# A written order of ticks for a step of a two-layer recurrent decoder trunk, on eight cores

## The edit

The two phases of a step become one list of 240 ticks, written out in `ORDER` for each of three engines (the three lists are alike). Threads that a step lacks are left out of the list. In it, 34 of the 44 `gu` ticks stand before the last `ci` tick, and 10 behind it, among the first ticks of `norm`, `cp`, `b2` and `out`; the first `dh` tick comes behind the last `gu` tick, and the `a2` ticks begin later than before. The groups of the modulation vector (`ada`) are put in evenly over the whole step. The order in which weights are loaded follows the list. What each tick does is unchanged.

```diff
 TICKS = {"ab": 14, "ci": 17, "scan": 47, "h2": 9, "gu": 4 * HM, "fin": 8,
          "a2": 10, "b2": 28, "cp": 6, "out": 22, "norm": 11, "dh": 24}
-WINDOW = {"h2": (0.0, 0.1), "gu": (0.06, 1.0), "fin": (0.0, 0.45), "norm": (0.0, 0.5), "cp": (0.0, 0.3),
-          "out": (0.08, 1.0), "a2": (0.0, 0.7)}
-ADA_GROUPS = {(0, 1): 16, (0, 2): 8, (1, 1): 16, (1, 2): 8, (2, 1): 20, (2, 2): 12}
+
+ORDER = {
+    "PE": (
+        "scan ci scan h2 ci scan fin h2*2 ab h2*2 scan h2*3 fin ab scan gu h2 ab scan gu ab fin scan gu ab gu "
+        "ab scan gu scan fin gu scan ab gu scan gu scan gu fin gu*2 ab scan gu ci scan gu fin ab scan ci scan "
+        "ci scan gu*2 fin scan gu ci scan gu scan gu scan fin ab gu scan gu scan ci gu scan gu scan*3 ci scan "
+        "gu ab scan*2 ab scan ci scan ci scan gu scan gu scan gu scan*2 ci scan*2 gu*2 scan gu scan ci ab "
+        "scan*2 gu ci scan ab scan ci gu ci gu scan gu*2 scan ci*2 norm cp gu b2 gu cp b2 cp b2 gu*2 out*2 "
+        "gu*2 norm b2 cp gu b2 gu*2 norm gu norm out norm dh b2 out dh cp dh norm b2 norm dh*2 out dh b2 norm "
+        "dh out dh a2 dh out b2 dh*3 b2 dh b2 norm out norm a2 out dh b2 a2 out b2 dh*4 b2 out norm a2 dh b2 "
+        "a2 b2 out b2 dh out a2*2 b2*3 out b2 a2 b2 out a2 b2*2 a2 dh cp out b2*2 out b2 dh*3 out b2 out*4"),
...
+ADA_GROUPS = {0: 24, 1: 24, 2: 32}
...
-def plan(s, ph):
+def plan(s):
 
     out = {}
-    if ph == 1:
-        if s < NS:
-            out["ab"] = out["ci"] = (s,)
-        if 1 <= s <= NS:
-            out["scan"] = (s - 1,)
-        if 2 <= s <= NS + 1:
-            out["h2"] = (s - 2,)
-        if 3 <= s <= NS + 2:
-            out["gu"] = ((s - 3) // 2, (s - 3) % 2)
-        if s % 2 and s >= NQ + 5 and s <= NS + 1:
-            out["fin"] = ((s - 5) // 2,)
-    else:
-        if s < NS:
-            out["a2"] = out["b2"] = out["cp"] = (s,)
-        if 1 <= s <= NS:
-            out["out"] = (s - 1,)
-        if s + 1 < NS:
-            out["norm"] = (s + 1,)
-        if 3 <= s <= NS + 2:
-            out["dh"] = ((s - 3) // 2, (s - 3) % 2)
-    if (s, ph) in ADA_GROUPS:
-        out["ada"] = (s, ph)
+    if s < NS:
+        for name in ("ab", "ci", "a2", "b2", "cp"):
+            out[name] = (s,)
+    if 1 <= s <= NS:
+        out["scan"] = out["out"] = (s - 1,)
+    if s + 1 < NS:
+        out["norm"] = (s + 1,)
+    if 2 <= s <= NS + 1:
+        out["h2"] = (s - 2,)
+    if 3 <= s <= NS + 2:
+        out["gu"] = out["dh"] = ((s - 3) // 2, (s - 3) % 2)
+    if s % 2 and s >= NQ + 5 and s <= NS + 1:
+        out["fin"] = ((s - 5) // 2,)
+    if s in ADA_GROUPS:
+        out["ada"] = (s,)
     return out
 
 
 def ticks_of(name, arg):
-    return ADA_GROUPS[arg] if name == "ada" else TICKS[name]
-
-
-def merged(threads):
-
-    keyed = []
-    for name, arg in threads.items():
-        a, b = WINDOW.get(name, (0.0, 1.0))
-        k = ticks_of(name, arg)
-        keyed += [(a + (b - a) * (i + 0.5) / k, name) for i in range(k)]
-    return [name for _, name in sorted(keyed, key=lambda x: x[0])]
-
-
-def weave(threads, running):
-    for n in merged(threads):
+    return ADA_GROUPS[arg[0]] if name == "ada" else TICKS[name]
+
+
+def merged(threads, engine):
+
+    names = []
+    for word in ORDER[engine].split():
+        name, _, k = word.partition("*")
+        if name in threads:
+            names += [name] * int(k or 1)
+    groups = ADA_GROUPS[threads["ada"][0]] if "ada" in threads else 0
+    at = [len(names) * i // groups for i in range(groups)]
+    for i in reversed(at):
+        names.insert(i, "ada")
+    return names
+
+
+def weave(threads, running, engine):
+    for n in merged(threads, engine):
         assert next(running[n], "end") != "end", n
     for n, g in running.items():
         assert next(g, "end") == "end", n
...
-        for ph in (1, 2):
-            threads = plan(s, ph)
-            seen = dict.fromkeys(threads, 0)
-            for name in merged(threads):
-                t, a = seen[name], threads[name]
-                seen[name] += 1
-                if name in ("ab", "ci"):
-                    for ch in {"ab": AB_PROJ, "ci": CI_PROJ}[name].get(t, ()):
-                        stream.append((s, ph, s // NTB, ch, ("in", s, ch)))
-                elif name == "out":
-                    for f in OUT_PROJ.get(t, ()):
-                        stream.append((s, ph, a[0] // NTB, C_OUT + f, ("out", a[0], f)))
-                elif name == "gu" and t % 2 == 0:
-                    q, hf = a
-                    m, g = hf * HM + t // 4, t // 2 % 2
-                    stream.append((s, ph, q // (NQ // L), C_GU + 2 * m + g, ("gu", q, m, g)))
-                elif name == "dh":
-                    q, hf = a
-                    first, end = (t // 3 * HM + x for x in D_PART[t % 3])
-                    for j in range((first + 7) // 8, (end + 7) // 8):
-                        stream.append((s, ph, q // (NQ // L), C_D + hf * NDS + j, ("dh", q, hf, j)))
+        threads = plan(s)
+        seen = dict.fromkeys(threads, 0)
+        names = merged(threads, "PE")
+        for i, name in enumerate(names):
+            t, a, part = seen[name], threads[name], i / len(names)
+            seen[name] += 1
+            if name in ("ab", "ci"):
+                for ch in {"ab": AB_PROJ, "ci": CI_PROJ}[name].get(t, ()):
+                    stream.append((s, s // NTB, ch, ("in", s, ch), part))
+            elif name == "out":
+                for f in OUT_PROJ.get(t, ()):
+                    stream.append((s, a[0] // NTB, C_OUT + f, ("out", a[0], f), part))
+            elif name == "gu" and t % 2 == 0:
+                q, hf = a
+                m, g = hf * HM + t // 4, t // 2 % 2
+                stream.append((s, q // (NQ // L), C_GU + 2 * m + g, ("gu", q, m, g), part))
+            elif name == "dh":
+                q, hf = a
+                first, end = (t // 3 * HM + x for x in D_PART[t % 3])
+                for j in range((first + 7) // 8, (end + 7) // 8):
+                    stream.append((s, q // (NQ // L), C_D + hf * NDS + j, ("dh", q, hf, j), part))
     return stream
 
 
...
     def tensor_program(eng):
         pe = HeldPe(eng)
@@ -877,8 +902,7 @@
         for _ in pe_norm(pe, 0):
             pass
         for s in range(NS + 3):
-            pe_run(pe, s, 1)
-            pe_run(pe, s, 2)
+            pe_run(pe, s)
         pe.flush()
 
...
         n = 0
         for s in range(NS + 3):
-            for ph in (1, 2):
-                count = sum(1 for x in STREAM if x[:2] == (s, ph))
-                groups = ADA_GROUPS.get((s, ph), 0)
-                given = 0
-                for i in range(max(count, 49)):
-                    while given < groups and given * count <= i * groups:
-                        ada_load()
-                        given += 1
-                    if ph == 1:
-                        x_traffic(s, i)
-                    if i < count:
-                        if not first_use(n):
-                            free_slot(sp, n)
-                            first = FIRST[STREAM[n][2], STREAM[n][3]]
-                            sp.wait_ge(*st_w[first % NWB].of(first))
-                            sp.dma_start(out=WBF[n % NWB][:], in_=wbf_d[STREAM[n][2], STREAM[n][3]]).then_inc(*ld_w[n % NWB].up(n))
-                        store_first(n - STORE_LAG)
-                        n += 1
-                if (s, ph) == (NTB - 1, 2):
-                    sp.wait_ge(*a_pe.of("i", s))
-                    sp.wait_ge(*c_pe.of("a", s))
-                    small(1)
-                if (s, ph) == (NTB + 1, 1):
-                    sp.wait_ge(*e_pe.of("gate", NTB - 1))
-                    sp.dma_start(out=GUP[:], in_=gup_d[1]).then_inc(*ld_gup.up(1))
+            count = sum(1 for x in STREAM if x[0] == s)
+            groups = ADA_GROUPS.get(s, 0)
+            given = 0
+            for i in range(max(count, 49)):
+                while given < groups and (i >= count or given <= groups * STREAM[n][4]):
+                    ada_load()
+                    given += 1
+                x_traffic(s, i)
+                if i < count:
+                    if not first_use(n):
+                        free_slot(sp, n)
+                        first = FIRST[STREAM[n][1], STREAM[n][2]]
+                        sp.wait_ge(*st_w[first % NWB].of(first))
+                        sp.dma_start(out=WBF[n % NWB][:], in_=wbf_d[STREAM[n][1], STREAM[n][2]]).then_inc(*ld_w[n % NWB].up(n))
+                    store_first(n - STORE_LAG)
+                    n += 1
+            if s == NTB - 1:
+                sp.wait_ge(*a_pe.of("i", s))
+                sp.wait_ge(*c_pe.of("a", s))
+                small(1)
+            if s == NTB:
+                sp.wait_ge(*e_pe.of("gate", NTB - 1))
+                sp.dma_start(out=GUP[:], in_=gup_d[1]).then_inc(*ld_gup.up(1))
```

(52 more changed lines are left out.)

## The computation

```python
for l in range(2):                                   # x is 2048 x 1024 for each of 8 sequences
    mod = (silu(c) @ ada_w[l] + ada_b[l])            # six shifts, scales and gates
    h = rmsnorm(x, norm1_g[l]) * (1 + sc1) + sh1
    p = h @ w_in[l]                                  # 1024 -> 3456
    ya = rglru_mixer(...)                            # group a: conv, gates, linear scan
    yb = hgrn2_mixer(...)                            # group b: chunks of 64, state 64 x 64 a head
    yc = rwkv7_mixer(...)                            # group c: delta rule, state 64 x 64 a head
    x = x + g1 * ((concat[ya, yb, yc] * mix_beta[l]) @ w_out[l])
    h = rmsnorm(x, norm2_g[l]) * (1 + sc2) + sh2
    x = x + g2 * ((silu(h @ w_gate[l]) * (h @ w_up[l])) @ w_down[l])   # d_ff 2816
return rmsnorm(x, final_g)
```

## Baseline

| what | value |
|---|---|
| median of 3 runs | 2769.6 us (2763.26, 2769.60, 2994.86) |
| the profiled execution | 2768.15 us, span of its slowest core 2766.6 us |
| spans of the 8 cores | 2742.9 to 2766.6 us |
| TensorE busy | 2263.8 us (82%), mean granted clock 0.907 |
| VectorE busy | 1587.6 us (57%) |
| ScalarE busy | 1160.6 us (42%) |
| share of the chain that ended last | PE 60%, DVE 18%, ACT 9%, DMA 7% |
| DMA | 478.56 MB, mean 173 GB/s |

### One profiled run, no edit

One profiled execution on the slowest core, in us unless ns is written; L12 is line 12 of the kernel. 1 busy time (PEld: TensorE's weight loads), 2 busy tenths in 40 slices (PEclk: granted clock), 3 DMA queues, 4 the chain that ended last, 5 costly groups with the idle time before them and its releaser, 6 DMA issues.

```text
span 2766.6 us, 59890 instructions; the slowest of 8 cores (2742.9 to 2766.6 us)
## 1 busy us (share of the span) xinstructions
PE 2263.8 (82%) x23669; PEld 1426.2 (52%) x24008; DVE 1587.6 (57%) x3216; ACT 1160.6 (42%) x2581; POOL 107.7 (4%) x213
## 2 busy tenths in 40 slices
PE   1647665888979897987979897989979897988988
PEld 1335444546556564555546564655546564555533
DVE  4376758555465656554465656556475656656433
ACT  1243525443543544453453545444453545443211
POOL 1100000101100000001000000110100000000000
PEclk7667767999989999998999999999999999999999
DMA  9966546878867353749747553988957352654463
GB/s 251 251 189 187 172 156 201 207 184 213 208 157 210 99 171 102 203 126 216 185 119 221 137 172 96 227 220 200 224 148 208 98 175 79 197 147 122 126 202 111
DMA packets 270454, 478.56 MB, mean 173 GB/s; under 512 B 25184, under 2 KB 76256, under 8 KB 270176
## 3 DMA queue, kind: packets, MB, share of 16 engines
q1 hardware_dynamic: 191168, 371.41, 44.0%
q0 software_dynamic: 29088, 52.97, 12.8%
q10 hardware_dynamic: 49920, 50.33, 6.2%
HBM read 441.06 MB, written 86.51 MB: 191 GB/s over the span
## 4 chain that ended last, share of the span: by engine, by line
PE 60%; DVE 18%; ACT 9%; DMA 7%; issue 4%; SPq 1%; ACTq 0%; DVEq 0%; POOL 0%; POOLq 0%
PE PS L107 60%; DVE RX L87 4%; DMA wbf<-wbf 3%; DVE FFN L90 2%; DVE NST L90 2%; ACT E L79 2%; DMA FFN<-ada_w 2%; ACT NSQ L79 1%; DVE RX L96 1%; DVE YC L87 1%; DMA xmid<-XO 1%; ACT RY L79 1%; DVE P L90 1%; ACT H L79 1%; ACT L79 1%
## 5 line engine op out<-in xcount | busy, mean ns | idle before, releaser
L107 PE MATMUL PS<-H,wbf 128*128 128x512 bf16 x2574 | 656.6, 383 | 58.0 <-ACT H L79 22.5
L107 PE MATMUL PS<-HBF,wbf 128*128 128x256 bf16 x3456 | 453.9, 288 | 82.0 <-ACT HBF L79 35.8
L107 PEld LDWEIGHTS PS<-HBF,wbf 128*128 128x128 bf16 x3456 | 340.8, 103 | 167.9 <-issue 44.6
L107 PEld LDWEIGHTS PS<-H,wbf 128*128 128x128 bf16 x2816 | 246.2, 98 | 271.7 <-issue 44.1
L107 PE MATMUL PS<-FFN,wbf 128*128 128x512 bf16 x1311 | 357.1, 406 | 30.5 <-DVE FFN L87 23.1
L107 PEld LDWEIGHTS PS<-FFN,wbf 128*128 128x128 bf16 x1408 | 141.6, 104 | 182.9 <-issue 63.7
L107 PEld LDWEIGHTS PS<-RX 64*64 64x64 bf16 x6144 | 128.5, 113 | 189.4 <-DVE RX L87 100.6
L87 DVE TENSOR_TENSOR FFN<-SG,PS 128x512 bf16<-128x512 f32 x176 | 120.1, 682 | 182.3 <-PE PS L107 167.7
L107 PE MATMUL PS<-RX 64*64 64x64 bf16 (+1 forms) x6144 | 163.2, 197 | 72.4 <-DVE RX L87 64.9
L82 ACT CAST RX<-PS 128x384 bf16<-128x384 f32 (+1 forms) x160 | 71.6, 447 | 347.6 <-PE PS L107 347.6
L79 ACT ACTIVATE SG<-PS 128x512 f32<-128x512 f32 x176 | 105.7, 600 | 221.7 <-PE PS L107 221.7
(11 more groups left out here) (205 smaller groups left out, 3716.9 us busy)
## 6 DMA issues: line engine op xcount, KB each, us to landing
wbf<-wbf SPq DMA_DIRECT2D x1088, 256.0 KB, 4.4
wbf<-wts POOLq DMA_DIRECT2D x202, 256.0 KB, 7.7
FFN<-ada_w SPq DMA_DIRECT2D x96, 512.0 KB, 6.4
xmid<-XO ACTq DMA_DIRECT2D x16, 1024.0 KB, 7.5
FFN<-xmid SPq DMA_DIRECT2D x64, 256.0 KB, 5.1
XN<-xT ACTq DMA_DIRECT2D x8, 1024.0 KB, 8.3
XO<-xT ACTq DMA_DIRECT2D x8, 1024.0 KB, 8.2
xend<-FFN SPq DMA_DIRECT2D x32, 256.0 KB, 5.4
```

Of the source, the lines that this page charges most:

```text
L107: return self.on(self.eng.matmul(*a, **k))
```

## Expected

TensorE was taken to bound steady steps, except behind the border (ScalarE, then VectorE). 9.5 + 3 - 1.7 = 10.8 us a step, cut to 8, over 13 steps: 104 us off 2769.6, so 2665 us, range 2585 to 2755.

## Measured

Change in run time: -8.8%.

The changed kernel takes 2527.02 us (median of 4 runs, 2518.32 to 2822.20) beside 2766.43 us for the kernel before: a ratio of 0.9122, 95% interval 0.9087 to 0.9157. That is 239 us less, where 104 were forecast. The profiled execution has a span of 2528.1 us on its slowest core; the cores lie between 2483.0 and 2528.1 us.

A forecast was written before the change was run, and what follows sets the result against it.

The forecast's parts named there:

- What bounds the kernel: Steady steps: TensorE sets the pace, except just behind the phase border, where ScalarE, then VectorE, are full; TensorE idles 12.3 us.
- The move: 10 gate and up ticks go behind the border: 9.5 us of independent TensorE work into 12.3 us of idle time.
- less 1.7: Behind the border: 2.5 more VectorE products at 682 ns fall into the stretch VectorE bounds, costing 1.7 us a step.
- a quarter off: Ahead of the border: the scan loses cover and its small matmuls already wait for VectorE; 10.8 us cut to 8.
- The order: At the border: a2 ticks and some of norm leave, easing ScalarE and VectorE; no row prices it, nothing added.
- The clock: Behind the border: 11.2 us of TensorE busy time at clock 0.78 and 0.68 shrink by about 3 us a step.
- The steps: Whole kernel: a step takes 152 us; 13 of 19 steps have all threads, so 8 us each gives 104 us.
- The other side: Full steps: bunched dependent ticks make in-order engines wait; 13 steps lose 65 us, about 2835 us; chance 0.08 for slower by over 2%.

## Review

### Why the prediction was wrong

The prediction had the place and the sign right and less than half of the size: 2665 us forecast with a floor of 2585, 2527.02 measured. The main cause of the gain is the new order of the ticks behind the phase border. It alone, with the ten gate and up ticks put back ahead of the border, took the kernel to 2603.78 us, ratio 0.9417. The move of the ten ticks, on which the forecast was built, took it alone to 0.9825, 1 to 2% below the same program with every thread spread evenly (the even list, 0.9917); on top of the new order it brought the last 77 us.

- **What bounds the kernel.** The forecast said TensorE sets the pace, except for some 37 us behind the border, where ScalarE and then VectorE are full and TensorE idles for 12.3 us at a falling clock. As a place this held: in the same stretch after the change TensorE is busy for 36.6 of 37.6 us and not 25.3, and an even order ahead of the border cost 9 us of 2527 in all, intervals overlapping (2.0 us in a steady step, won back in the first three steps).
- **The move: 9.5 us of work into idle time, plus 3 for the clock, less 1.7, a quarter off, 8 us a step.** Measured: 4.1 us a step with everything else even (157.3 to 153.2), 5.4 on top of the new order. The term failed behind the border and not ahead of it. Ahead, 8.0 of the 9.5 us went, so at most 1.5 us of cover was lost there, where the quarter had taken off 2.7. The reason given for that quarter was a misreading: the 72.4 us of idle time ahead of the small matmuls were taken for the scan's. By shape, 60.4 of them stand ahead of the 64x32 products, which are b2's, behind the border; the scan's are 64x64:

```profile
L107 PE MATMUL PS<-RX 64*64 64x64 bf16 x5376 | 137.9, 198 | 12.0 <-DVE RX L87 6.3 <-ACT RX L82 2.8 <-DVE RX L99 2.3
...
L107 PE MATMUL PS<-RX 64*64 64x32 bf16 x768 | 25.4, 189 | 60.4 <-DVE RX L87 58.7
```

Behind, the part grew by 3.9 us where it should have shrunk. TensorE's 12.3 us were not free room: they were waits of dependent products in an in-order queue, and in the even order work put beside them leaves most of the waits where they are (idle 16.9 us a step without the move, 15.5 with it). The moved products also need ScalarE and VectorE in the stretch that these two fill. VectorE's share had been counted (1.7 us), ScalarE's had not: 52 table loads more at 1283 ns, 66.8 us in all, about 5 us in each full step. No run tells how much of the 3.9 us the table loads are. The Trainium skill, "ScalarE: Activation LUTs", section "What ACT_TABLE_LOAD costs", gives 1283 ns for the load, and the trace agrees. The same section adds a drain of about 1380 ns for each switch; here the next activation starts some 10 ns after the load (with b2 spread evenly, a load from 1122.69 for 1.28 us and the activation at 1123.98), so it was not paid.
- **The order: named, but without a price.** The forecast said that a2 and some of norm leave the border, that this eases the two engines, and that no row prices it, and then put it into the sum as nothing. This is the step that failed. The order behind the border was worth 12.5 us a step, some two thirds of the 17.9 us between the even list and the change. Nor was it the relief that the forecast had named: with a2 put back a step is only 1.8 us longer, and in the stretch behind the border VectorE is busy for 30.8 us (32.0 before) and ScalarE for 31.3 (26.5 before). What changed is what stands ahead of what in the queues of the three engines. Rows for it were at hand: the waits of the kernel before sum up to 51.6 us for b2's results, 47.6 for the group norm's and 34.6 for b2's operands in twelve steps, 11 us a step, waits that the new order took away and the move alone mostly did not. That 11 is so near to 12.5 is in part luck: with the order alone 4.7 us a step of another wait came (for the squares of a norm), TensorE's idle time fell by 8.2 us a step, and the rest is busy time that got shorter. No single thread carries the gain: with b2 put back to even places the kernel took 2588.58 us (62 more), with a2 put back 2553.76 (27 more); put into the even order with the ten ticks moved, b2's places alone gave nothing that could be told from noise, and those of b2, a2 and out together 3.8%. The remaining 2.7%, with norm and cp, was not taken apart.
- **The clock.** Three microseconds a step were forecast for the clock staying up. TensorE's busy time fell by 6.2 us a step between the even list and the change (140.4 to 134.2, from 1684.60 and 1610.52 us in twelve steps, both with full records), while the mean granted clock of the steps rose from 0.95 to 0.98. The matmuls are the same, and those that got shorter stand behind the border; the down products and the output projection, in the even list and then after the change:

```profile
L107 PE MATMUL PS<-FFN,wbf 128*128 128x512 bf16 x1408 | 377.8, 408 | 32.0 <-DVE FFN L87 23.1
L107 PE MATMUL PS<-YAB,wbf 128*128 128x256 bf16 x640 | 107.0, 306 | 1.3 <-DVE YCC L90 1.3
```

```profile
L107 PE MATMUL PS<-FFN,wbf 128*128 128x512 bf16 x1408 | 329.5, 383 | 15.2 <-DVE FFN L90 11.1
L107 PE MATMUL PS<-YAB,wbf 128*128 128x256 bf16 x640 | 95.2, 281 | 8.1 <-DMA wbf<-wbf 4.1
```

So the term was right in kind and about half of the size: it was worked out for 19.6 us of one step alone. That the clock is all of the 6.2 us was not shown by a run of its own. In the stretch behind the border the clock had been at 0.78 and 0.68 after TensorE had been idle in gaps of 1.7 to 2.4 us; after the change the one gap there is 0.96 us and the clock stays at 1.00. The Trainium skill, "TensorE: Matmul & The Clock Gate", section "Part 1: The HAM clock gate", names idling as what throttles the clock and 1.2 and 2.4 GHz as its two levels; the trace agrees.
- **The steps.** The sum was made on a step of 152 us. The mean of twelve is 156.8; 208 of the 239 us come from them. Thirteen steps were counted as having all threads; the last of them has no `norm`. Another 23 us come from a part that the forecast left out, the modulation groups and loads spread over whole steps: with that alone the kernel was at 0.9917, and its fourth step began 41 us earlier.
- **The other side.** It was feared that bunched dependent ticks would treble TensorE's waits for VectorE, for about 2835 us. Bunches are there (`scan*3`, `b2*3`, `out*4`), but the idle time ahead of the small matmuls, mostly b2's and not the scan's as the fear had it, fell from 72.4 to 28.6 us. One wait grew: a block's store goes out from ScalarE's queue as the next step begins, and the load that follows it there waits for it. ScalarE waited so for 16.1 us in 3 cases before; in the twelve steps of the kernel after:

```profile
ACT G L79 <- DMA xmid<-XO: 80.8, 8, 19.3
```

TensorE loses 30.3 us to this on the slowest core (6 waits for the copy of E, which stands behind it) and 14.9 us on core 2. With the down ticks spread evenly over the last three quarters, the ScalarE wait fell to 15.7 us in 2 cases and the kernel took 2500.99 us. The two go together in these runs; that the one is the cause of the other was not tested by itself, and what makes the store slower is open.

### What to carry to other kernels

Idle time of an engine that runs in order is not simply room that other work can fill: ask first which dependent instruction stands at its end, and whether the engine that feeds it has older, less urgent work in its queue. Take the waits of one steady stretch, summed by who released them, as a first size of what an order can win, and split a group by shape before it is put down to one stage. Price the order before the move. And where work goes to another stretch, count what its helpers cost there, down to the table loads of ScalarE, which depend on what it comes to stand beside.

### What the runs showed of the hardware

- A table load of ScalarE took 1283 ns in the mean in every run. Where the activation behind it waited for nothing else, it began 10 to 20 ns later (all 72 loads in the twelve steps of the changed kernel). The number of loads followed the order alone: 39 with no gate products among b2's exponentials, in even or written order; 91 with the ten ticks there; 117 with these, the written order and b2 alone put back to even places. The activations were the same in all.
- The 1 MB store of a block from ScalarE's queue took 7.5 us in the median before and 12.4 after, and 26.4 us in one case on the chain, from 1142 to 1168 us, where the DMA engines were full (the view gives a share of 1.04). With the down ticks spread evenly it took 7.0 us. A load that waits for such a store in ScalarE's own queue held ScalarE for up to 19.3 us.
- In the 37.6 us behind the border TensorE's granted clock was 1.00 throughout after the change, with one idle gap of 0.96 us. Before, it was 1.00 in the first 18 us and 0.78 and 0.68 in the rest, after gaps of 1.7 to 2.4 us.
- The same eight cores with the same program differed: a step of the changed kernel took 139.4 us on the slowest core and 136.5 on another, in the same execution.
